# Router scores from raw rows, tokens chosen pair by pair, and twelve weight rooms in a two-block network kernel

**Trace summary.** One profiled execution on the slowest core, in us unless ns is written; L12 is line 12 of the kernel. 1 busy time (PEld: TensorE's weight loads), 2 busy tenths in 40 slices (PEclk: granted clock), 3 DMA queues, 4 the chain that ended last, 5 costly groups with the idle time before them and its releaser, 6 DMA issues. The chain is left out here.

```text
span 3059.3 us, 42583 instructions
## 1 busy us (share of the span) xinstructions
PE 2822.5 (92%) x18114; PEld 1633.1 (53%) x18114; DVE 1152.4 (38%) x2254; ACT 664.6 (22%) x1525; POOL 295.4 (10%) x383
## 2 busy tenths in 40 slices
PE   8999998999898899999999797999999699989988
PEld 3344663446576445558888643664444444444443
DVE  1051451195345178626656466440013211111111
ACT  3110331111233164314333115331001000000000
POOL 0000110000001000006666201000000000000000
PEclk9999998997888999999999899999999799999999
DMA  5451014241001420101101313005120499999998
GB/s 200 174 206 55 1 50 110 69 83 57 0 1 35 163 84 34 40 23 32 31 31 37 108 68 131 1 1 228 66 71 37 195 427 427 426 427 426 427 426 358
DMA packets 129843, 441.23 MB, mean 144 GB/s; under 512 B 21446, under 2 KB 34890, under 8 KB 102129
## 3 DMA queue, kind: packets, MB, share of 16 engines
q1 hardware_dynamic: 129654, 438.50, 37.2%
HBM read 428.21 MB, written 10.26 MB: 143 GB/s over the span
## 5 line engine op out<-in xcount | busy, mean ns | idle before, releaser
L357 PE MATMUL banks<-weight_ring,rows_turned 128*128 128x512 f32 (+1 forms) x1576 | 670.7, 585 | 18.3 <-DMA weight_ring<-in_w_in 14.4
L357 PEld LDWEIGHTS banks<-weight_ring,rows_turned 128*128 128x128 f32 x1576 | 295.2, 192 | 382.8 <-issue 378.7
L2536 PE MATMUL banks<-rows_turned,weight_ring 128*128 128x512 f32 (+1 forms) x640 | 225.6, 512 | 1.5 <-PEq L1404 1.5
L4072 PE MATMUL banks<-weight_ring,chosen_turned 128*64 128x512 f32 (+1 forms) x696 | 174.5, 558 | 10.2 <-DMA weight_ring<-in_w_up 6.5
L4072 PE MATMUL banks<-expert_weights_early,chosen_turned 128*64 128x512 f32 (+1 forms) x672 | 169.3, 558 | 11.6 <-DMA expert_weights_early<-in_w_up 8.0
L2536 PEld LDWEIGHTS banks<-rows_turned,weight_ring 128*128 128x128 f32 x640 | 122.5, 192 | 96.1 <-issue 86.9
L1472 PE MATMUL banks<-weight_ring,mix_turned 128*128 128x512 f32 x320 | 138.3, 593 | 3.0 <-DMA weight_ring<-in_l_w_out 1.6
L4174 DVE TENSOR_TENSOR hidden<-hidden,banks 128x512 f32<-128x512 f32 (+1 forms) x24 | 14.0, 639 | 325.5 <-PE banks L4072 325.5
L4072 PEld LDWEIGHTS banks<-weight_ring,chosen_turned 128*64 128x64 f32 x696 | 62.4, 137 | 97.7 <-issue 93.9
L357 PE MATMUL banks<-weight_ring,branch_turned 128*128 128x512 f32 x256 | 112.3, 593 | 0.8 <-ACT branch_turned L3469 0.8
L4072 PEld LDWEIGHTS banks<-expert_weights_early,chosen_turned 128*64 128x64 f32 x672 | 60.8, 137 | 95.2 <-issue 91.4
(11 more groups left out here) (551 smaller groups left out, 4438.4 us busy)
## 6 DMA issues: line engine op xcount, KB each, us to landing
weight_ring<-in_w_gate SPq DMA_DIRECT2D x29, 1408.0 KB, 17.2
weight_ring<-in_w_up SPq DMA_DIRECT2D x29, 1408.0 KB, 15.2
expert_weights_early<-in_w_gate SPq DMA_DIRECT2D x28, 1408.0 KB, 18.9
expert_weights_early<-in_w_up SPq DMA_DIRECT2D x28, 1408.0 KB, 16.4
expert_weights_early<-in_w_down SPq DMA_DIRECT2D x36, 1024.0 KB, 17.0
weight_ring<-in_w_down SPq DMA_DIRECT2D x35, 1024.0 KB, 17.5
weight_ring<-in_l_w_in SPq DMA_DIRECT2D x15, 2048.0 KB, 8.9
weight_ring<-in_ada_w SPq DMA_DIRECT2D x12, 2048.0 KB, 8.1
```

The source lines that it names most:

```text
L357: ins = kit.nc.tensor.matmul(self.bank(u), lhsT, rhs, start=(k == 0), stop=(k == nk - 1))
L2536: ins = nc.tensor.matmul(kit.ps[:, bank(u), 0:n], w[:, k, f * P:(f + 1) * P], hT[:, k, h0:h0 + n], start=(k == 0), stop=(k == KD - 1))
L4072: ins = nc.tensor.matmul(kit.ps[64 * s:64 * s + 64, 3 * mat + i, 0:nn], xe[:, p % 2, k0 + j, s * CAP:(s + 1) * CAP], w[s][:, j, n0:n0 + nn ...
```

**Timings so far.**

| | before |
|---|---|
| median of three runs | 3061.44 us |
| lowest, highest | 3060.88, 3066.49 us |
| profiled execution: its time, its span | 3061.13 us, 3059.3 us |
| TensorE busy | 2822.5 us (92%) |
| VectorE busy | 1152.4 us (38%) |
| ScalarE busy | 664.6 us (22%) |
| GpSimd busy | 295.4 us (10%) |
| bytes moved over the span | 441.23 MB, mean 144 GB/s |
| mean granted TensorE clock | 0.962 |

**Task.**

```python
x_mid = x + mod_x[2] * mix_x                       # mix_x = (gated branches) @ w_o
h2 = rms_norm_2(x_mid, norm2_g) * (1.0 + scale) + shift

def expert_choice_moe(h, router_w, w_gate, w_up, w_down):
    affinity = softmax((h @ router_w).astype(F32), axis=-1)
    gate, idx = lax.top_k(jnp.swapaxes(affinity, 1, 2), cap)     # cap = 64
    xe = jax.vmap(lambda hb, ib: hb[ib])(h, idx)
    hid = silu(einsum('becd,edf->becf', xe, w_gate)) * einsum('becd,edf->becf', xe, w_up)
    ye = einsum('becf,efd->becd', hid, w_down) * gate[..., None]
    return scatter_add(idx, ye)
x = x_mid + mod_x[5] * expert_choice_moe(h2, router_w, w_gate, w_up, w_down)
```

**Modification.** The two halves of each row tile of x are turned as they are (not normed) as soon as that half is complete, and are copied without scale or bias. The router weights are multiplied by the gain instead, the shift's share of the scores is a product of its own, and the row's reciprocal root is applied to the scores after they are summed. ScalarE loads the table of Exp at the end of the block. `choice` is made for one pair at a time; the next pair's is made while a pair's products run. The counting product takes 4 matmuls instead of 10; the second copy of the turned affinities is made by ScalarE from a transpose of its own. Buffers of two pairs become buffers of one, the chosen rows go into the place of a modulation row that is no longer needed, and the SBUF so freed holds four late rooms instead of one: twelve in all. Gate products of a pair wait for the first half of its chosen k-tiles, then for the second; the turning of the weighted choice moves behind gate and up.

```diff
+LATE_ROOMS = 4
...
-        ss = kit.sb(st, "square_sums", [P, TX])
+        shifted_router = kit.sb(st, "shifted_router", [P, KD, E])
+        shift_sums = kit.sb(st, "router_shift_sums", [P, E])
...
-            def turn_tile(t):
-                pe.wait_ge(scaled.sem, scaled(t + 1))
-                if t == 0:
+            def turn_part(j):
+                h, t = j // TX, j % TX
+                flow.wait_taken(pe, last + j + 1)
+                if j < 2:
                     wait_kept(pe, JOBS - 1)
                 else:
...
+                    pe.wait_ge(kept[1 - j % 2].sem, kept[1 - j % 2]((JOBS - KD, KD)[j % 2] + j // 2))
+                for q in range(4):
+                    at = (4 * h + q) // 2 * 2 * P + q % 2
+                    ins = nc.tensor.transpose(kit.ps[:, 6 + j % 2, q * P:(q + 1) * P], x[:, t, at:at + 2 * P - q % 2:2], kit.ident)
+                ins.then_inc(turned.sem, 1)
+            def score(t, h):
+                j = h * TX + t
+                pe.wait_ge(kept[1 - j % 2].sem, kept[1 - j % 2]((JOBS - KD, KD)[j % 2] + j // 2 + 1))
+                for k in range(4 * h, 4 * h + 4):
+                    ins = nc.tensor.matmul(kit.ps[:, 4 + t % 2, t // 2 * E:t // 2 * E + E], hT[:, k, t * P:(t + 1) * P], router[:, k, :], start=(k == 0), stop=(k == KD - 1))
                 return ins
+            def score_shift():
+                pe.wait_ge(router_ready.sem, router_ready(1))
+                nc.tensor.matmul(kit.ps[:, 5, 2 * E:3 * E], kit.part("ones"), shift_sums[:, :], start=True, stop=True)
             for j in range(KD):
                 turn(j)
...
             behind = {n: lambda n=n: turn_delta(KD + n) for n in range(KD)}
             for n in range(2):
                 behind[from_delta + TX + 1 + n] = lambda n=n: (turn_sum(2 * KD + 2 * n), turn_sum(2 * KD + 2 * n + 1))
-            behind[last + TX + 1] = lambda: turn_tile(0)
-            behind[last + TX + 2] = lambda: (turn_tile(1), flow.wait_taken(pe, last + TX), pe.wait_ge(loaded.sem, loaded(32)), score(0))
-            behind[last + TX + 3] = lambda: (turn_tile(2), score(1))
+            behind[last + TX] = lambda: (turn_part(0), turn_part(1))
+            behind[last + TX + 1] = lambda: (turn_part(2), turn_part(3), turn_part(4))
+            behind[last + TX + 2] = lambda: (turn_part(5), score_shift(), score(0, 0), score(0, 1), score(1, 0))
+            behind[last + TX + 3] = lambda: (turn_part(6), score(1, 1), score(2, 0))
             halves = {last + 1: lambda: turn_sum(2 * KD + 4), last + 2: lambda: (turn_sum(2 * KD + 5), turn_sum(2 * KD + 6)),
                       last + 3: lambda: (turn_sum(2 * KD + 7), wait_kept(pe, JOBS - 1))}
             flow.tensor(pe, {from_delta: lambda pe: wait_kept(pe, 2 * KD - 1), last: lambda pe: wait_kept(pe, 2 * KD + 3)}, halves, behind)
-            turn_tile(TX - 1)
-            score(TX - 2)
-            score(TX - 1).then_inc(scored.sem, 1)
+            score(3, 0)
+            turn_part(7)
+            score(2, 1)
+            score(3, 1).then_inc(scored.sem, 1)
...
+        def keep_part(j):
+            h, t = j // TX, j % TX
+            dst = hT[:, 4 * h:4 * h + 4, t * P:(t + 1) * P]
+            src = kit.ps[:, 6 + j % 2, :].rearrange("p (k n) -> p k n", k=4)
+            if j % 2:
+                nc.vector.tensor_copy(dst, src).then_inc(kept[0].sem, 1)
+            else:
+                nc.scalar.activation(dst, src, ACT.Copy).then_inc(kept[1].sem, 1)
+        def take_part(eng, j):
+            eng.wait_ge(turned.sem, turned(JOBS + j + 1))
+            keep_part(j)
         def scalar(act):
             for j in range(1, KD, 2):
...
             for j in range(KD, 3 * KD):
                 if job_side(j):
                     keep(act, 1, j)
-            act.wait_ge(gains_ready.sem, gains_ready(1))
+            take_part(act, 0)
+            take_part(act, 2)
             for t in range(TX):
+                if t == 1:
+                    take_part(act, 4)
+                if t == 3:
+                    take_part(act, 6)
                 flow.wait_taken(act, last + TX + t + 1)
...
                 root(kit, ss[:, t:t + 1]).then_inc(rooted.sem, 1)
-                if t:
-                    keep_tile(act, 1, t - 1)
-            keep_tile(act, 1, TX - 1)
+            nc.scalar.activation(sq[:, 0:1], kit.eps, ACT.Exp)
...
+            step(dve, nc.vector.tensor_tensor(shifted_router[:, :, :], router[:, :, :], shift2.unsqueeze(2).broadcast_to([P, KD, E]), ALU.mult))
+            nc.vector.tensor_reduce(shift_sums[:, :], shifted_router[:, :, :].rearrange("p k e -> p e k"), AX_X, ALU.add)
+            step(dve, nc.vector.tensor_tensor(router[:, :, :], router[:, :, :], g2[:, :].unsqueeze(2).broadcast_to([P, KD, E]), ALU.mult))
+            dve.sem_inc(router_ready.sem, 1)
             dve.wait_ge(x_landed.sem, x_landed(16))
...
                 flow.vector(dve, last + TX + t)
+                take_part(dve, 2 * t + 1)
                 dve.wait_ge(rooted.sem, rooted(t + 1))
                 step(dve, nc.vector.reciprocal(ss[:, t:t + 1], ss[:, t:t + 1]))
...
+                if t < TX - 1:
+                    scale_tile(kit, normed, x, ss, t)
         elementwise(kit, vector=vector, scalar=scalar, tensor=tensor, sync=sync)
+def scale_tile(kit, normed, x, roots, t):
+    return kit.nc.vector.tensor_scalar(normed[:, t, :].rearrange("p (i j q) -> p i q j", j=2, q=P), x[:, t, :].rearrange("p (i q j) -> p i q j", j=2, q=P),
+                                       roots[:, t:t + 1], None, ALU.mult)
...
-        choice = sb("choice", [P, TX, SLOTS_ALL])
+        choice = sb("choice", [P, TX, P])
         aff = sb("affinity", [P, TX, E])
...
+        slot = sb("slot", [P, TX, E])
+        xe = rows[:, 0, :].rearrange("p (k n) -> p k n", k=KD)
+        weighted = sb("choice_weighted", [P, TX, P])
+        back = sb("choice_turned", [P, SEQ])
+        late = sb("expert_weights_late", [P, LATE_ROOMS, ExpertStream.ROOM])
+        for i in range(LATE_ROOMS):
+            weights.add_room(late[:, i, :])
+        def choose(p):
+            of_pair = lambda v: v.unsqueeze(3).broadcast_to([P, TX, 2, CAP])
+            return nc.vector.tensor_tensor(choice[:, :, :].rearrange("p t (e s) -> p t e s", e=2), of_pair(slot[:, :, 2 * p:2 * p + 2]),
+                                           kit.part("slot_iota").unsqueeze(1).unsqueeze(1).broadcast_to([P, TX, 2, CAP]), ALU.is_equal)
         with ExitStack() as es:
...
                 ins.then_inc(aff_turned.sem, 1)
+                for t in range(TX):
+                    ins = nc.tensor.transpose(kit.ps[0:E, 5, t * P:(t + 1) * P], aff[:, t, :], kit.ident)
+                ins.then_inc(aff_turned.sem, 1)
                 pe.wait_ge(chosen.sem, chosen(1))
...
                 pe.wait_ge(chosen_rows.sem, chosen_rows(1))
-                for t in range(TX):
-                    for s in range(t + 1):
-                        ins = nc.tensor.matmul(kit.ps[:, 3, t * E:(t + 1) * E], kit.part("upper" if s == t else "ones"), sel[:, s, :], start=(s == 0), stop=(s == t))
+                nc.tensor.matmul(kit.ps[:, 3, 0:TX * E].rearrange("p (t e) -> p t e", t=TX), kit.part("upper"), sel[:, :, :], start=True, stop=False)
+                for s in range(TX - 1):
+                    n = TX - 1 - s
+                    ins = nc.tensor.matmul(kit.ps[:, 3, (s + 1) * E:TX * E].rearrange("p (t e) -> p t e", t=n), kit.part("ones"),
+                                           sel[:, s:s + 1, :].broadcast_to([P, n, E]), start=False, stop=(s == TX - 2))
                 ins.then_inc(counted.sem, 1)
...
                 nc.scalar.activation(aff[:, :, :], aff[:, :, :], ACT.Exp).then_inc(exps.sem, 1)
+                act.wait_ge(aff_turned.sem, aff_turned(2))
+                nc.scalar.activation(affT[:, :], kit.ps[0:E, 5, :], ACT.Copy).then_inc(aff_kept.sem, 1)
...
                 view = lambda b: kit.ps[:, b, 0:TX * E].rearrange("p (t e) -> p t e", t=TX)
-                step(dve, nc.vector.tensor_reduce(mx[:, :], view(4), AX_X, ALU.max))
-                step(dve, nc.vector.tensor_tensor(aff[:, :, :], view(4), bc(mx), ALU.subtract))
+                step(dve, nc.vector.tensor_tensor(aff[:, :, :].rearrange("p (i b) e -> p i b e", b=2), kit.ps[:, 4:6, 0:2 * E].rearrange("p b (i e) -> p i b e", i=2),
+                                                  roots[:, :].rearrange("p (i b) -> p i b", b=2).unsqueeze(3).broadcast_to([P, 2, 2, E]), ALU.mult))
+                step(dve, nc.vector.tensor_tensor(aff[:, :, :], aff[:, :, :], kit.ps[:, 5, 2 * E:3 * E].unsqueeze(1).broadcast_to([P, TX, E]), ALU.add))
+                step(dve, nc.vector.tensor_reduce(mx[:, :], aff[:, :, :], AX_X, ALU.max))
+                step(dve, nc.vector.tensor_tensor(aff[:, :, :], aff[:, :, :], bc(mx), ALU.subtract))
                 dve.sem_inc(shifted.sem, 1)
...
                 dve.sem_inc(aff_ready.sem, 1)
+                scale_tile(kit, normed, x, roots, TX - 1)
```

(87 more changed lines are left out.)

10 lines of the change are left out of this document (removed).

**Estimate beforehand.** The experts' weight stream was taken as the bound: first used room, bytes still to load, then a tail. A 15 us shorter way plus 10.2 us from rooms gave 25 us: 3061.4 - 25 = 3036.4 us, range 3031 to 3042.

**Effect.** The edit hardly moved the run time (-0.46%).

The changed kernel takes 3047.2 us (median of 7 runs, 3043.5 to 3054.92), the kernel before 3061.44 us (7 runs, 3058.45 to 3066.49). The ratio is 0.9954, with a 95% interval of 0.9941 to 0.9966: faster, by 14.2 us between the medians, where 25 us had been forecast. All ratios here are of executions at the usual mean granted clock (0.957 or more); one of the kernel before moved by 256 bytes, 3382.73 us at a mean clock of 0.823, is in none of them. The profiled execution of the changed kernel is its slowest, 3054.92 us with a span of 3053.1 us; the code ahead of the change, which is the same in both, ran some 9 us later in it, so the traces are compared by stretches and not by their ends.

The account below looks back on a forecast made before the run.

Parts of the forecast that it names:

- the one that kept the rate of the experts' stages at the 426 GB/s read before: In the experts' stages, the weight stream sets the pace and DMA still moves 426 GB/s after the change.
- Three rooms more take 10.2 us off the stream: Three more chunks (4.33 MB) load while the router chooses and DMA would idle; at 426 GB/s that saves 10.2 us.
- The path to the first used room gets 15 us shorter: From scoring to the first used expert room: shorter scoring, counting, choice, copies, table and gate start together win 15 us.
- scores, after the last w_o product: From last w_o product to end of scores: raw rows cut 14.2 us to about 6.5 us.
- more work among the w_o products: Among the w_o products, 2.6 us more work stands, leaving 5 us won in scoring.
- softmax to choice: counting, choice, copies, table: Router: counting falls from 4.45 to about 1.5 us, choice from 4.63 to about 0.6; copies and early table save 0.6.
- first pick to gate: Behind the first pick, gate products start about 2 us sooner.
- a lower clock at the first pick: At the first pick, a lower granted clock after less work ahead of it would cost 1 to 2 us.
- 17 us of slack in each pair: In each expert pair, TensorE waits about 17 us for w_up, so changes inside a pair stay invisible from the second on.
- a loss of over 20 us a pair: In the expert pairs, single buffers costing over 20 us a pair would use up the slack and outweigh the 25 us won.
- The strongest way to the other side: In expert pairs, single buffers put VectorE, GpSimd and TensorE in a row, ending at 3062 to 3070 us; slower 0.02.

**Why the prediction was wrong.**

The forecast was 3036.4 us, 25 us less than before, in a range from 3031 to 3042 us; measured were 3047.2 us, 14.2 us less. The direction was right and the size was not.

**The main cause: the weight stream lost 1% of its rate because a new 16-byte tile moved its target buffers by 32 bytes, off the place modulo 256 bytes that they had before.** The step that failed is the one that kept the rate of the experts' stages at the 426 GB/s read before. The expert weights are loaded chunk by chunk into buffers of SBUF, here called rooms. After the change these stages show 422 GB/s at the same full DMA share of 1.01. With the small tile widened to 256 bytes, which puts the rooms back at their old place modulo 256, the changed kernel had 427 to 428 GB/s and took 3037.64 us, 27.4 us under the kernel before on the same chip (ratio 0.9905, against 0.9954 as changed). The kernel before with an unused 16-byte tile ahead of its rooms fell to 422 GB/s and rose by a ratio of 1.0031 (1.0019 to 1.0042); with an unused tile of 256 bytes it kept 427 GB/s and its time (1.0002). From the first refill to the last pair's output the misplaced rooms cost 7.7 us with twelve rooms (624.3 - 616.6) and 7.0 us with nine (633.9 - 626.9).

This much is shown, with two limits. Each of these edits moved the small buffers declared behind the tile as well as the rooms. And with its rooms back the changed kernel was 27.4 us under the kernel before instead of 14.2; the stream accounts for 7.7 of these 13 us, and the rest is not explained.

Why the place counts is only argued. The Trainium skill, in "DMA: Bandwidth & Descriptors", section "How a descriptor splits into AXI transactions", says that a descriptor is split into transactions of 256 bytes, and that a read which does not start at a 256-byte boundary fetches the bytes below its start too, at the cost of additional 32-byte beats. Here it is the written end that moved. The runs bound the step: 64 bytes past the old place gave 423 GB/s, 32 past it 422, 256 past it 427; 128 was not tried. Two things do not fit that page as it stands. By an estimate from its rule, 64 bytes would cost one more beat than 32. In the runs the rate at 64 was not lower. And the size is larger: the packets over 512 bytes between 2450 and 3000 us have 9700 bytes on average (232.06 MB in 23939 packets). One more beat of 32 bytes would be 0.3% of that, by an estimate from that page's rule. The measured fall is 1.2%. In the traces a packet of 11264 bytes took 426 ns instead of 422 and one of 8192 bytes 313 instead of 309, a cost for each packet and not for its bytes. Four of the rooms, which lie in the ring of the earlier weight stream, had been 32 bytes off the others all along, and in the kernel before most of their packets took 422 ns; only when the others had moved too were they slow, so it is not a fixed price for each room.

**Three rooms more take 10.2 us off the stream: right.** The changed kernel with nine rooms and with twelve took 633.8 and 624.3 us for the stream, 9.5 us less, both 32 bytes off; 64 bytes off it was 633.0 and 622.8 us, 10.2 us less. At the old place modulo 256 only the kernel before with nine rooms can be set beside the changed one with twelve: 626.7 and 616.6 us, 10.1 us less.

**The path to the first used room gets 15 us shorter: the term was 2.7 us too large.** Measured from the same load ahead of the changed part it is 12.3 us (318.3 to 306.0). Its parts:

| part | forecast us | measured us |
|---|---|---|
| scores, after the last w_o product | 7.7 | 14.5 - 6.4 = 8.1 |
| more work among the w_o products | -2.6 | 259.7 - 264.2 = -4.4 |
| softmax to choice: counting, choice, copies, table | 7.6 | 27.65 - 20.53 = 7.1 |
| first pick to gate | 2 | 10.9 - 9.5 = 1.4 |

The second line is the one that missed. The stage windows of the changed kernel, 2 us each, show the granted clock around the small score products and the large ones behind them:

```profile
2364.00:2366.00 2.00, 2.00 (x21) 2.00 (x19) 1.97 (x4) 0.17 (x1) 0.00 (x0) 1.00 0.00 0
2366.00:2368.00 2.00, 2.00 (x12) 1.74 (x12) 1.02 (x3) 1.27 (x3) 0.00 (x0) 0.70 0.00 0
2368.00:2370.00 2.00, 2.00 (x4) 0.71 (x3) 0.69 (x1) 0.00 (x0) 0.00 (x0) 0.50 0.00 0
2370.00:2372.00 2.00, 2.00 (x6) 1.04 (x5) 0.00 (x0) 0.00 (x0) 0.00 (x0) 0.95 0.00 0
```

TensorE ran 26 product instructions of 128 x 16 between the last two w_o groups; before, 16 at that spot. Towards their end the granted clock went to half, 0.50 or 1.2 GHz; it was back at 2.4 GHz some 3 us later, and the last w_o group took 8.57 us instead of 7.11. That is 1.5 us, besides 2.9 us that are left for the work itself. That the small products bring the clock down is not shown, and it is not certain to fall. It fell in four of the five traces that hold this code. In the fifth, the changed kernel with nine rooms 64 bytes off, the clock stayed at 1.00 behind the same products:

```profile
2354.00:2356.00 2.00, 2.00 (x15) 1.67 (x15) 1.02 (x3) 1.44 (x3) 0.00 (x0) 1.00 0.00 0
2356.00:2358.00 2.00, 2.00 (x6) 0.89 (x5) 0.92 (x1) 0.00 (x0) 0.00 (x0) 1.00 0.00 0
```

There the last w_o group took 7.11 us, and from the w_o load to the release of the ring 122.1 us passed, against 123.8 us with the fall and 119.3 us before: 2.7 us for the work, close to the 2.6 of the forecast. The last line of the table has the same mark: 64 pick products took 9.51 us instead of 8.72, because more of them ran at a clock of 0.50 (until about 2407.8, 4.5 us after they began; before until about 2408.3, 2.8 us after they began). That the counting product ahead of them is 2.6 us shorter fits, but was not tried by itself. The forecast had named a lower clock at the first pick as a risk of 1 to 2 us; it was 0.8.

**"17 us of slack in each pair": misread, without consequence.** The 17 us in the chain of waits are the way of one transfer from issue to landing. A pair of the changed kernel that waits for no weights takes 73.7 us (2412.81 to 2486.54), and a pair of the kernel before took 80.9 us (2574.43 to 2655.31), so the slack is 7 us:

```profile
2574.43 19.07 PE banks L4072 x96
...
2655.31 19.07 PE banks L4072 x96
```

The forecast took a loss of over 20 us a pair as the point from which single buffers would hurt; 7 us would have done it, so that they stayed invisible is in part luck. Single buffers and the choice made pair by pair fit into that: after the change TensorE still waits for w_up, and with twelve rooms at the old place modulo 256 611.2 us pass from the first refill to the last down products; the forecast's 10.2 us off the 621.5 of the kernel before give 611.3.

The sum with what was measured: 12.3 us on the way and 10.1 us from the rooms, less 7.7 us for their place, are 14.7 us; the medians differ by 14.2 us. The strongest way to the other side, a pair slowed by its single buffers, did not occur.

**What to carry to other kernels.**

Where a stage is bound by its weight stream, the start of the target buffers can be part of its price: work out their addresses modulo 256 before and after a change, as a small tile declared ahead of large ones moves them all. Here 32 bytes cost 7 to 8 us of a stream of some 620 us. And when an experiment is to restore a place, compare the address with the old one and not with a rule; a multiple of 64 looked like a cure here and was none. A second trace of the same code tells whether a fall of the clock belongs to the change or to one execution. Read the length of a transfer in the chain of waits as transit, and take the slack from a round that does not wait.

**What the runs showed of the hardware.**

At a full DMA share (1.01) loads of 1 to 1.4 MB ran at 426 to 428 GB/s while the rooms outside the ring had their old place modulo 256 bytes, and at 422 to 423 GB/s with them 32 or 64 bytes past it, for nine rooms and for twelve. A packet of 11264 bytes took 422 ns in the one case and 426 ns in the other, one of 8192 bytes 309 and 313 ns. More transfers in the queue (27 us from issue to landing instead of 17) cost no rate. In four of the five traces of the changed code the granted clock went to 0.50 near the end of some 3 us of 128 x 16 products, though TensorE was busy throughout; in the fifth it stayed at 1.00 behind the same products. And code that no run touched reached the last load of w_in between 2099.87 and 2111.69 us in the eight traces, so single executions of this kernel can't be compared by their ends when differences are below 10 us.
